# Interleaving the logit products of two stick-breaking heads by row halves of TensorE

### Which function is being tuned?

```python
def attend_stick_breaking(q, q_pos, k, v, k_pos):
    z = jnp.einsum('bqhd,bkhd->bhqk', q, k).astype(jnp.float32) * (SB_HEAD_DIM ** -0.5)
    mask = (k_pos[None, :] < q_pos[:, None])[None, None]
    log_beta = jax.nn.log_sigmoid(z)
    log_keep = jnp.where(mask, jax.nn.log_sigmoid(-z), 0.0)
    between = lax.cumsum(log_keep, axis=3, reverse=True) - log_keep
    a = jnp.where(mask, jnp.exp(log_beta + between), 0.0).astype(v.dtype)
    return jnp.einsum('bhqk,bkhd->bqhd', a, v)
```

### What does the change do?

`z_products` takes several heads. It waits for all that they need first, then issues each block of the logits for every head in turn, so that instructions on partitions 0 to 63 and on 64 to 127 alternate; the additions of the mask (`late_b`) stay head by head, each head's last one signals it. Heads 2 and 3 are made by one such call, which stands behind the transposes of tile 10, where head 2 stood ahead of them. ScalarE's and VectorE's orders are untouched.

```diff
-                def z_products(h):
-                    t, pb = h // 2, 64 * (h % 2)
-                    if h == SBH - 1:
-                        pe.wait_ge(kq_cp[0], at(kq_cp, l, 12))
-                    elif h:
-                        pe.wait_ge(a_raw[0], at(a_raw, l, h))
-                    if h == 0:
+                def z_products(*heads):
+                    for h in heads:
+                        if h == SBH - 1:
+                            pe.wait_ge(kq_cp[0], at(kq_cp, l, 12))
+                        elif h:
+                            pe.wait_ge(a_raw[0], at(a_raw, l, h))
+                    if 0 in heads:
                         pe.wait_ge(made_once[0], 5)
                     for lo, kt_, q0, nq in SB_BLOCKS:
-                        mm(zcol(h, lo, nq), kst[pb:pb + 64, t, KO[kt_]:KO[kt_] + P], qs[pb:pb + 64, t, q0:q0 + nq],
-                           start=(lo in (0, 512, 1024)), stop=True, skip_group_check=True)
+                        for h in heads:
+                            t, pb = h // 2, 64 * (h % 2)
+                            mm(zcol(h, lo, nq), kst[pb:pb + 64, t, KO[kt_]:KO[kt_] + P], qs[pb:pb + 64, t, q0:q0 + nq],
+                               start=(lo in (0, 512, 1024)), stop=True, skip_group_check=True)
                     for lo, kt_ in SB_SAMPLE:
-
-                        mm(zcol(h, lo, DEC), kst[pb:pb + 64, t, KO[kt_]:KO[kt_] + P], qs[pb:pb + 64, t, SEQ:T],
-                           start=False, stop=True, skip_group_check=True)
-                    for lo, n in ((0, P), (512, P), (896, P), (1024, P), (1344, DEC)):
-                        ins = mm(zcol(h, lo, n), ident_b[:, :], late_b[:, 0:n], start=False, stop=True, skip_group_check=True)
-                    ins.then_inc(z_mm[0], 1)
+                        for h in heads:
+                            t, pb = h // 2, 64 * (h % 2)
+                            mm(zcol(h, lo, DEC), kst[pb:pb + 64, t, KO[kt_]:KO[kt_] + P], qs[pb:pb + 64, t, SEQ:T],
+                               start=False, stop=True, skip_group_check=True)
+                    for h in heads:
+                        for lo, n in ((0, P), (512, P), (896, P), (1024, P), (1344, DEC)):
+                            ins = mm(zcol(h, lo, n), ident_b[:, :], late_b[:, 0:n], start=False, stop=True, skip_group_check=True)
+                        ins.then_inc(z_mm[0], 1)
...
                 kq_turn(9)
-                z_products(2)
                 kq_turn(10)
-                z_products(3)
+                z_products(2, 3)
                 kq_turn(11)
```

### Where does the old version spend its time?

How to read it: one execution, slowest core, us unless ns; L and a number is a source line. 1 busy time by engine, 2 the same in 40 slices (tenths; PEclk the granted TensorE clock), 3 DMA queues, 4 the chain that set the end, 5 groups by cost and what they waited for, 6 DMA issues and landing times.

```text
span 1352.2 us, 20026 instructions
## 1 busy us (share of the span) xinstructions
PE 1283.7 (95%) x7566; PEld 1020.7 (75%) x7566; DVE 894.5 (66%) x1352; ACT 717.0 (53%) x1160; POOL 251.7 (19%) x196
## 2 busy tenths in 40 slices
PE   7999998999999999999889999889999999999997
PEld 6785655999998757777577857569999977577764
DVE  5536757876676377887675276668666653878875
ACT  6337856654445345666352387566554534455551
POOL 0310040334330010100333000403433200200102
PEclk9999999999999999999999999999999999999999
DMA  8243030132226369998913200302242162899955
GB/s 275 69 145 100 1 125 1 45 121 87 87 101 234 144 267 398 412 409 291 296 65 95 58 0 0 126 1 87 79 125 87 63 265 113 346 396 412 418 199 214
DMA packets 93304, 228.46 MB, mean 169 GB/s; under 512 B 16459, under 2 KB 60517, under 8 KB 80230
## 3 DMA queue, kind: packets, MB, share of 16 engines
q1 hardware_dynamic: 81126, 179.42, 36.5%
q0 software_dynamic: 7904, 32.64, 6.6%
q10 hardware_dynamic: 4176, 15.09, 2.8%
HBM read 198.57 MB, written 33.79 MB: 172 GB/s over the span
## 4 chain that ended last, share of the span: by engine, by line
PE 42%; DVE 3%; ACT 2%; issue 2%; DMA 1%; PEld 0%; PEldq 0%; ACTq 0%; DVEq 0%; POOLq 0%
PE ps L1568 4%; PE ps L1353 3%; PE ps L1352 3%; PE ps L1354 3%; PE ps L1544 2%; PE ps L1546 2%; PE ps L1545 2%; PE ps L989 2%; PE ps L991 2%; PE ps L990 2%; PE ps L1330 1%; PE ps L1406 1%; PE ps L1408 1%; PE ps L1407 1%; PE ps L1529 1%
## 5 line engine op out<-in xcount | busy, mean ns | idle before, releaser
L888 POOL DMA_INDIRECT rows_back<-xrow_d,row_of x32 | 34.6, 1082 | 423.2 <-PE ps L1529 220.8
L2287 DVE TENSOR_TENSOR wr_r<-wr,work_r 128x512 fp32r<-128x512 f32 (+3 forms) x130 | 95.2, 760 | 25.0 <-ACT work_r L1673 22.2
L1352 PE MATMUL ps<-big_r,work_r 128*128 128x272 f32 x384 | 111.4, 290 | 0.0
L1354 PE MATMUL ps<-big_r,wr_r 128*128 128x272 f32 x384 | 111.1, 289 | 0.0
L1546 PE MATMUL ps<-ew_r,rows_tok_r 128*128 128x512 f32 x256 | 99.9, 390 | 0.0
L2287 DVE TENSOR_TENSOR ew_r<-ew,gu_hi_a_r 128x2048 fp32r<-128x2048 f32 x32 | 73.0, 2286 | 17.0 <-ACT gu_hi_a_r L2093 17.0
L856 POOL TENSOR_TENSOR gate_m<-wr 128x512 f32<-128x512 f32 x24 | 33.4, 1393 | 250.7 <-PE ps L1354 250.3
L990 PE MATMUL ps<-x_ybr_r,work_r 128*128 128x272 f32 x256 | 74.2, 290 | 0.0
L1860 ACT ACTIVATE work<-ps 128x272 f32<-128x272 f32 x72 | 28.5, 396 | 85.0 <-PE ps L1354 84.9
L1352 PEld LDWEIGHTS ps<-big_r,work_r 128*128 128x128 f32 x384 | 73.3, 191 | 0.0
L1354 PEld LDWEIGHTS ps<-big_r,wr_r 128*128 128x128 f32 x384 | 72.9, 190 | 0.0
(11 more groups left out here) (435 smaller groups left out, 3906.3 us busy)
## 6 DMA issues: line engine op xcount, KB each, us to landing
wr<-in_w_in SPq DMA_DIRECT2D x64, 512.0 KB, 4.6
ew<-in_w_exp_gate SPq DMA_DIRECT2D x32, 1024.0 KB, 6.8
ew<-in_w_exp_up SPq DMA_DIRECT2D x32, 1024.0 KB, 10.6
ew<-in_w_exp_down SPq DMA_DIRECT2D x32, 1024.0 KB, 9.8
wr<-in_w_out SPq DMA_DIRECT2D x16, 512.0 KB, 4.9
rows_d<-yo_a ACTq DMA_DIRECT2D x14, 512.0 KB, 8.7
rows_d<-yo_b ACTq DMA_DIRECT2D x14, 512.0 KB, 8.1
rows_d<-in_zeros POOLq DMA_DIRECT2D x10, 512.0 KB, 9.3
```

What stands on the lines that cost most here:

```text
L888: pool.indirect_dma_start(xg[:, e % 2, :], None, xrow_d, bass.IndirectOffsetOnAxis(ap=row_of[:, e:e + 1], axis=0)).then_inc(xg_in[e % 2][0 ...
L1352: mm(bank(b, HALF), hi, x_hi, start=(k == 0 and name in ("A11", "A12", "S1")), stop=False, skip_group_check=True)
L1354: ins = mm(bank(b, HALF), lo, x_hi, start=False, stop=(k == 3), skip_group_check=True)
L2287: return v_.tensor_tensor(o_, a, b, op)
```

### How long did it take before?

| quantity | value |
|---|---|
| time, median of 3 (lowest to highest) | 1355.77 us (1354.32 to 1357.33) |
| profiled execution: its time | 1354.02 us |
| its span in the trace | 1352.2 us |
| TensorE matmuls busy | 1283.7 us (95%) |
| VectorE busy | 894.5 us (66%) |
| ScalarE busy | 717.0 us (53%) |
| GpSimd busy | 251.7 us (19%) |

### What was expected?

Head 2's logits, feeding a serial ScalarE and VectorE chain, set the end. Delays of 2.6 us in layer 1 and 1.9 to 2.9 in layer 0 sum to about +5 us: 1361.0 us, 8 in 10 between 1357.5 and 1366.0.

### Faster or slower?

The kernel now needs 0.74% more time.

| quantity | before | after |
|---|---|---|
| time, median (lowest to highest) | 1356.55 us (1353.71 to 1359.53), 6 executions | 1366.18 us (1364.33 to 1371.69), 6 executions |
| ratio after to before | | 1.0074, 95% interval 1.0059 to 1.0090 |
| profiled execution: time, span | 1354.02, 1352.2 us | 1371.69, 1369.8 us |
| TensorE matmuls busy | 1283.7 us | 1288.0 us |
| from the transposes of tile 9 to the first MLA scores, layer 0 | 27.35 us | 31.33 us |

The account below looks back on a forecast made before the run.

Parts of the forecast that it names:

- What sets the end: In layer 1 TensorE feeds a serial ScalarE and VectorE chain; the end is set by when head 2's logits are complete.
- That two heads run at once on the two row halves: Heads 2 and 3: products of 2.42 us each overlap, priced like one head; TensorE saves up to 2.9 us per layer.
- The new place of head 2's logits: TensorE idles 2.2 us before tile 10's transposes; net 2.6 us later in layer 1, 1.9 to 2.9 in layer 0.
- The clock: TensorE's new idle stretches may lower the granted clock again; no size was given.

### Why was the prediction wrong?

The kernel took 1366.18 us, 9.6 us more than before; 1361.0 us were predicted, with a range to 1366.0. The direction and the mechanism were right, and one term was left out of the sum.

- **What sets the end: right.** The forecast was that the logits of head 2 decide, through ScalarE's Abs, Exp and Ln and VectorE's softplus, not TensorE's busy time. With the alternation alone, at the old place of head 2, TensorE saved some 3 us per layer, and the time was 1355.39 us against 1357.08 (ratio 0.9990, 0.9977 to 1.0004): most of the freed time became waits. In the changed kernel the suffix sums of head 2 waited for the value products at the halved clock, which ended 0.75 us behind VectorE's cast in layer 1 (849.50 against 848.75), and these in turn stood behind ScalarE's Abs of head 2; with the clock kept full the suffix sums waited 0.90 us for VectorE, as forecast.
- **That two heads run at once on the two row halves: right.** At full clock 16 instructions of the pair took 2.43 us, 8 of one head 2.42. The Trainium skill, page "TensorEngine Tiling (Array Packing)", overview, promises up to twice the speed where the contraction is 64 long or less; these rows agree.
- **The new place of head 2's logits, behind the transposes of tile 10, priced at 2.6 us in layer 1 and 1.9 to 2.9 us in layer 0: right in layer 1, not shown by itself in layer 0.** The transposes of tile 10 waited 2.28 us for VectorE's scaling, and with TensorE's waits filled, so that the clock stayed full, head 2's logits were complete 3.34 us later (3.3 predicted), and each layer's stretch from the transposes of tile 9 to the first MLA scores took 28.1 us against 25.57 us at full clock before (layer 1): 2.5 us per layer, 5.0 in all, as much as the whole predicted sum. Layer 0 took 27.35 us in the kernel before, with the clock low in its value products, so there the same 28.1 us is only 0.7 us more.
- **The clock: the step that failed.** The prediction said only that the new waits "may lower the clock again" and put nothing into the sum. They lowered it in both layers, to 0.50 (1.2 instead of 2.4 GHz), first within the transposes of tile 10 and the products, then for the value products. The stretches took 31.33 and 31.65 us where full clock takes 28.1: 6.8 us. The kernel before had lost 1.8 us of this kind in layer 0 (27.35 against 25.57), so 5.0 us of it are new. Place and clock, 5.0 us each, make the 10.06 us by which the traces differ there.
- **The main cause** is thus where the products stand, not how they alternate: behind transposes whose input came 2.3 us later, so that TensorE idled; in the traces half of the loss is delay and half the halved clock. With the same order and no alternation the kernel was 19.5 us slower (1376.59 us), with the same alternation and the old order not slower, and with the same order and alternation and TensorE kept busy in three of its waits 1.3 us slower (1358.40 us, ratio 1.0007, 0.9991 to 1.0024). Keeping it busy in the first wait alone, ahead of the transposes of tile 10, brought the time to 1359.18 us.

What stays open is how the loss divides between delay and clock: by the medians the kernel with the three waits filled is only 1.3 us above the kernel before (at most 3.3 us by the interval), while the traces at full clock say 5.0 less the 1.8 that the kernel before lost in its trace. Executions of the kernel before spread from 1353.1 to 1361.8 us, and its one trace shows no fall in layer 1; those of 1361.78 and 1360.12 us had a mean granted clock of 0.988 over their span, against 0.994 in the traced one, so these two ran longer at the low clock, but where was not traced. Likewise the filled first wait gives 7.0 us by the medians and 4.2 in the traced stretches.

### What carries over to other kernels?

Before an operation is moved ahead of another, find in the timeline when its input is ready: here the transposes came 2.3 us too early, and everything behind them in TensorE's order, the head of the longest chain too, had to wait. Price a new wait of TensorE twice, once as delay and once as what runs behind it at the halved clock; the trace of the kernel before showed such a fall already, in layer 0 behind a wait of 0.61 us. A saving of engine time is worth little where the engine only feeds another engine's chain whose first input comes no earlier: with the alternation alone some 3 us of TensorE per layer brought the last value products of layer 1 forward by 0.8 us, and the clock, low behind the new waits, took that back.

### What did the runs show of the hardware?

The low clock did not come back under all work alike. In the changed kernel it was back about 3 us after it fell, within the alternating products; with the same products head by head TensorE was busy without a gap for about 12 us (837.0 to 849.2 in layer 1), and the clock, which fell within the first products, stayed at 0.50 to the end of that time, each head taking 4.3 to 4.6 us instead of 2.42; it was back at 1.00 only from about 854.4 us, near the end of the value products. Where the clock was full on arrival, as in the kernel before, single heads ran through at 2.42 us. So the alternation was worth some 10 us at the low clock (1376.59 against 1366.18 us) and nothing measurable where the products ran at the full one (1355.39 against 1357.08 us, ratio 0.9990, 0.9977 to 1.0004). Falls also differ between executions of the same kernel: with the three waits filled, the clock fell in layer 1's suffix sums in one traced execution (3.46 and 6.99 us) and nowhere there in the other (1.98 and 3.82 us).
